# Expert choice at the start of a layer handed on in parts, and small inputs loaded later, in a two-layer decoder with product-key experts

## The diff under test

Unit 0 and unit 5 no longer choose both heads ahead of the dots. The first eight experts of the first head are computed and signalled first, then the other eight; the second head is chosen in steps behind the dot groups 0 to 3, and the gates are exponentiated and normalised for each head by itself. The choice of unit 1 moves two groups later. GpSimd waits for experts in eights. At the start, only the lower bounds are loaded at once; positions, sinks, norm weights, first key and the two blocks of x wait for the four forget-gate units. The mask multiply in front of the scan becomes a copy of the first column of each chunk into a zeroed tile, and the mask tile goes.

```diff
+LAYER_FIRST, CHOICE_LATER = (0, 5), 2
...
+def gates_of(u, h1):
+
+    return h1 if u == 0 else u + 1 + (h1 if u == 5 else 1)
...
-            for dst, src in ((B.lb_t, lb), (B.pos_i, positions), (sink_t, sinks), (norm_t, norm_w),
-                             (first_t, first_key)):
-                pool.dma_start(dst[:], src).then_inc(small_in, 16)
-            pool.dma_start(h_a[:], x_a).then_inc(rows_in, 16)
-            pool.dma_start(h_b[:], x_b).then_inc(rows_in, 16)
+            pool.dma_start(B.lb_t[:], lb).then_inc(lb_in, 16)
...
+            pool.wait_ge(unit_done, U_Q)
+            for dst, src in ((B.pos_i, positions), (sink_t, sinks), (norm_t, norm_w), (first_t, first_key)):
+                pool.dma_start(dst[:], src).then_inc(small_in, 16)
+            pool.dma_start(h_a[:], x_a).then_inc(rows_in, 16)
+            pool.dma_start(h_b[:], x_b).then_inc(rows_in, 16)
...
-                if first % TOPK == 0:
-
-                    pool.wait_ge(expert_ready, 2 * u + first // TOPK + 1)
+                if first % 8 == 0:
+
+                    pool.wait_ge(expert_ready, 4 * u + first // 8 + 1)
...
-            def exp_gates(u):
-                act.wait_ge(gate_in, u + 1)
-                act.activation(B.gate[:, u, :], B.gate[:, u, :], ACT.Exp).then_inc(gate_exp, 1)
+            def exp_gates(u, h0, h1):
+                act.wait_ge(gate_in, gates_of(u, h1))
+                g = B.gate[:, u, h0 * TOPK:h1 * TOPK]
+                act.activation(g, g, ACT.Exp).then_inc(gate_exp, 1)
...
-            exp_gates(0)
+            exp_gates(0, 0, 1)
...
-                if u < A_UNITS and i == LAST_PAIRS:
-                    exp_gates(u + 1)
+                if g == 1:
+                    exp_gates(0, 1, 2)
+                if u < A_UNITS and i == LAST_PAIRS + (CHOICE_LATER if u == 0 else 0):
+                    exp_gates(u + 1, 0, 2)
...
-            exp_gates(5)
+            exp_gates(5, 0, 1)
             for g in range(5 * NG, 6 * NG):
                 gelu(g)
+                if g == 5 * NG + 1:
+                    exp_gates(5, 1, 2)
...
-            dve.wait_ge(small_in, 16 * 5)
+            dve.wait_ge(lb_in, 16)
...
+            own(dve.memset(B.first[:], 0.0))
...
-                    own(dve.tensor_tensor(chunks(B.first[:]), chunks(f),
-                                          B.mask_first[:].unsqueeze(1).broadcast_to([P, NCH, CHUNK]), ALU.mult))
+                    own(dve.tensor_copy(chunks(B.first[:])[:, :, 0:1], chunks(f)[:, :, 0:1]))
...
+            dve.wait_ge(small_in, 16 * 4)
...
-            def top_pairs(u, h0):
-                h1 = h0 + 1
+            def pair_sums(u, h0):
                 v4 = B.val[:].rearrange("p (h c) k -> p h c k", c=2)
                 own(dve.tensor_tensor(
                     B.cand[:, h0, :].rearrange("p (a b) -> p a b", a=TOPK),
                     v4[:, h0, 0, :].unsqueeze(2).broadcast_to([P, TOPK, TOPK]),
                     v4[:, h0, 1, :].unsqueeze(1).broadcast_to([P, TOPK, TOPK]), ALU.add))
-                top16(B.top_s, B.top_j, B.cand, B.cand_cut, range(h0, h1))
+
+            def pair_gates(u, h0):
+                h1 = h0 + 1
                 last = dve.tensor_tensor(
                     B.gate[:, u, :].rearrange("p (h k) -> p h k", h=2)[:, h0:h1], B.top_s[:, h0:h1],
                     B.top_s[:, h0:h1, 0:1].broadcast_to([P, 1, TOPK]), ALU.subtract)
-                if h1 == 2:
+                if h1 == 2 or u in LAYER_FIRST:
...
+            def top_experts(u, h0, a=0, b=TOPK):
                 h1 = h0 + 1
-                k = slice(h0 * TOPK, h1 * TOPK)
-                j = B.top_j[:, h0:h1].rearrange("p h k -> p (h k)")
+                k = slice(h0 * TOPK + a, h0 * TOPK + b)
+                j = B.top_j[:, h0, a:b]
...
+                                         B.key_sel[:, 1, k], ALU.mult, ALU.add).then_inc(expert_ready, (b - a) // 8)
+
+            def top_first(u):
+
+                pair_sums(u, 0)
+                own(dve.max(B.top_s[:, 0, 0:8], B.cand[:, 0, :]))
+                dve.max_index(B.top_j[:, 0, 0:8], B.top_s[:, 0, 0:8], B.cand[:, 0, :])
+                own(dve.match_replace(B.cand_cut[:, 0, :], B.top_s[:, 0, 0:8], B.cand[:, 0, :], LOWEST))
+                top_experts(u, 0, 0, 8)
+                own(dve.max(B.top_s[:, 0, 8:16], B.cand_cut[:, 0, :]))
+                own(dve.max_index(B.top_j[:, 0, 8:16], B.top_s[:, 0, 8:16], B.cand_cut[:, 0, :]))
+                pair_gates(u, 0)
+                top_experts(u, 0, 8, 16)
+
+            def top_gates(u, h0, h1):
+                dve.wait_ge(gate_exp, gates_of(u, h1))
+                g = B.gate[:, u, :].rearrange("p (h k) -> p h k", h=2)[:, h0:h1]
+                own(dve.tensor_reduce(B.gsum[:, h0:h1], g, AX, ALU.add))
+                own(dve.reciprocal(B.gsum[:, h0:h1], B.gsum[:, h0:h1]))
+                own(dve.tensor_tensor(g, g, B.gsum[:, h0:h1].unsqueeze(2).broadcast_to([P, h1 - h0, TOPK]),
+                                      ALU.mult))
...
+            def second_head(u, i):
+
+                if i == 0:
+                    top_gates(u, 0, 1)
+                    top_keys(u, 1)
+                elif i == 1:
+                    top_pairs(u, 1)
+                elif i == 2:
+                    top_experts(u, 1)
+                elif i == 3:
+                    top_gates(u, 1, 2)
+
+            top_keys(0, 0)
+            top_first(0)
             dve.wait_ge(hA_ready, 1)
             for g in range(5 * NG):
                 u, i = divmod(g, NG)
                 if g == A_UNITS * NG:
                     dve.wait_ge(h_spread, 1)
                 dot_group(g, hps_a if u < A_UNITS else hps_b)
-                if g == 0:
-                    top_gates(0)
-                else:
+                if g:
                     weight_group(g - 1)
+                if u == 0:
+                    second_head(0, i)
                 if u < A_UNITS:
 
-                    if i in CHOICE:
-                        step, head = CHOICE[i]
+                    at = i - CHOICE_LATER if u == 0 else i
+                    if at in CHOICE:
+                        step, head = CHOICE[at]
                         {"keys": top_keys, "pairs": top_pairs, "experts": top_experts}[step](u + 1, head)
-                    elif i == GATES:
-                        top_gates(u + 1)
+                    elif at == GATES:
+                        top_gates(u + 1, 0, 2)
...
-            top_by_head(5)
-            top_gates(5)
+            top_keys(5, 0)
+            top_first(5)
             dve.wait_ge(h_spread, 2)
             for g in range(5 * NG, 6 * NG):
                 dot_group(g, hps_1)
                 if g > 5 * NG:
                     weight_group(g - 1)
+                second_head(5, g - 5 * NG)
...
```

More of the change, by code:

```diff
@@ L177, in build @@
              ("past", [P, HEADS], F32), ("first", [P, SEQ], F32), ("tmp", [P, SEQ], F32),
-             ("mask_att", [P, P], I32), ("mask_first", [P, CHUNK], F32), ("lb_t", [P, 2, HEADS], F32),
+             ("mask_att", [P, P], I32), ("lb_t", [P, 2, HEADS], F32),
              ("lb_m", [P, HEADS], F32), ("lb_f", [P, HEADS], F32), ("lb_1", [P, HEADS], F32),
@@ L228, in build @@
         decays, kl_turned, kl_read = sem("decays"), sem("kl_turned"), sem("kl_read")
+        lb_in = sem("lb_in")
         att_raw, att_ready, past_sum, past_set, delta, state_ready = (
@@ L363, in _ @@
             own(pool.tensor_copy(B.mask_att[:], B.ones[:]))
-            own(pool.memset(B.mask_first[:], 1.0))
-            own(pool.affine_select(out=B.mask_first[:], in_=B.mask_first[:], compare_op=ALU.is_equal,
-                                   fill=0.0, base=0, pattern=[[1, CHUNK]], channel_multiplier=0))
             for k in range(HALF):
@@ L1308, in top_pairs @@
                     B.top_s[:, h0:h1, 0:1].broadcast_to([P, 1, TOPK]), ALU.subtract)
-                if h1 == 2:
+                if h1 == 2 or u in LAYER_FIRST:
                     last.then_inc(gate_in, 1)
-            def top_experts(u, h0):
+            def top_pairs(u, h0):
+                pair_sums(u, h0)
+                top16(B.top_s, B.top_j, B.cand, B.cand_cut, range(h0, h0 + 1))
+                pair_gates(u, h0)
+            def top_experts(u, h0, a=0, b=TOPK):
                 h1 = h0 + 1
-                k = slice(h0 * TOPK, h1 * TOPK)
-                j = B.top_j[:, h0:h1].rearrange("p h k -> p (h k)")
+                k = slice(h0 * TOPK + a, h0 * TOPK + b)
+                j = B.top_j[:, h0, a:b]
                 dve.tensor_scalar(B.j_int[:, 0, k], j, 4, None, ALU.logical_shift_right)
@@ L1321, in top_experts @@
                     own(dve.tensor_tensor(
-                        B.pick[:, k], iota[:, 0:TOPK].unsqueeze(1).broadcast_to([P, TOPK, TOPK]),
-                        B.j_f[:, c, k].unsqueeze(2).broadcast_to([P, TOPK, TOPK]), ALU.is_equal))
+                        B.pick[:, k], iota[:, 0:TOPK].unsqueeze(1).broadcast_to([P, b - a, TOPK]),
```

(6 more changed lines are left out.)

## What the kernel has to compute

```python
def _peer(h, w_pq, sub_keys, u_tab, v_tab):
    q = (xf @ w_pq).reshape(T, 8, 2, 128)
    s = einsum('thcd,hckd->thck', q, sub_keys)          # 128 scores for each half key
    s1, i1 = top_k(s[:, :, 0], 16); s2, i2 = top_k(s[:, :, 1], 16)
    cand = s1[..., :, None] + s2[..., None, :]          # 256 sums
    top_s, j = top_k(cand, 16); idx = take(i1 * 128 + i2, j)
    gate = softmax(top_s)
    a = einsum('td,thkd->thk', x, u_tab[idx])           # rows of 1024 floats
    return einsum('thk,thkd->td', gate * gelu(a), v_tab[idx])

# forget gates of HGRN2, in chunks of 32 tokens
fg = lb + (1 - lb) * sigmoid(f); b = cumsum(log(fg)) inside each chunk
```

## The kernel as it stood

| | |
|---|---|
| time, median of 3 | 873.65 us (872.16 to 875.67) |
| the profiled execution's own time | 879.19 us |
| span of its slowest core (core 1); all cores | 877.5 us; 865.2 to 877.5 us |
| busy: TensorE, VectorE, GpSimd, ScalarE | 66%, 57%, 42%, 11% |
| HBM traffic over the span | 292 GB/s |
| chain that ended last, DMA share | 41% |

### One profiled run, no edit

How to read it: one execution, slowest core, us unless ns; L and a number is a source line. 1 busy time by engine, 2 the same in 40 slices (tenths; PEclk the granted TensorE clock), 3 DMA queues, 4 the chain that set the end, 5 groups by cost and what they waited for, 6 DMA issues and landing times.

```text
span 877.5 us, 8080 instructions; the slowest of 8 cores (865.2 to 877.5 us)
## 1 busy us (share of the span) xinstructions
PE 578.6 (66%) x2824; PEld 315.2 (36%) x2824; DVE 501.6 (57%) x1324; ACT 99.3 (11%) x218; POOL 372.9 (42%) x415
## 2 busy tenths in 40 slices
PE   5999999749779777766766747765336578422323
PEld 3987976515335433222222212221002255200000
DVE  1799435858555586546764568554643521663534
ACT  1331131010100010000100001000100031110000
POOL 3000000536546564654655646556563300356550
PEclk9999899869979999987998989787557698755555
DMA  8997335689999999999999999999999999779994
GB/s 235 340 325 262 128 145 195 206 269 305 322 315 317 327 323 327 318 335 318 325 325 298 314 333 320 318 319 322 327 330 303 290 332 257 293 252 316 333 334 172
DMA packets 65640, 257.20 MB, mean 293 GB/s; under 512 B 7312, under 2 KB 7456, under 8 KB 60608
## 3 DMA queue, kind: packets, MB, share of 16 engines
q0 software_dynamic: 55648, 202.02, 70.8%
q1 hardware_dynamic: 9952, 54.66, 19.1%
HBM read 256.52 MB, written 0.13 MB: 292 GB/s over the span
## 4 chain that ended last, share of the span: by engine, by line
DMA 41%; PE 22%; DVE 12%; POOL 10%; issue 8%; another core or an unknown queue 5%; SPq 1%; ACT 1%; POOLq 0%; DVEq 0%
DMA v_rows<-v_dram,expert 19%; DMA u_rows<-u_dram,expert 14%; PE ps L728 10%; DMA raw<-stream_dram 7%; POOL v_rows L377 5%; POOL u_rows L377 5%; PE ps L422 3%; PE ps L435 2%; DVE u_rows L1351 2%; DVE tmp L1096 2%; PE ps L732 1%; PE ps L493 1%; PE ps L677 1%; DVE lo L267 1%
## 5 line engine op out<-in xcount | busy, mean ns | idle before, releaser
L1351 DVE SCALAR_TENSOR_TENSOR u_rows<-u_rows,ps 128x1024 f32<-128x1024 f32 x192 | 232.5, 1220 | 226.1 <-DMA u_rows<-u_dram,expert 149.4
L728 PE MATMUL ps<-v_rows,weight 128*128 128x512 f32 x512 | 271.1, 678 | 129.6 <-DVE weight L1364 64.6
L377 POOL DMA_INDIRECT u_rows<-u_dram,expert x192 | 182.6, 951 | 225.0 <-DVE expert L1328 142.1
L377 POOL DMA_INDIRECT v_rows<-v_dram,expert x192 | 181.3, 944 | 184.7 <-PE ps L728 83.9
L728 PEld LDWEIGHTS ps<-v_rows,weight 128*128 128x128 f32 x512 | 104.5, 215 | 289.5 <-issue 187.8
L732 PE MATMUL ps<-v_rows,weight 128*32 128x256 f32 x512 | 65.0, 613 | 129.4 <-DVE weight L1364 63.0
L732 PEld LDWEIGHTS ps<-v_rows,weight 128*32 128x32 f32 x512 | 14.1, 139 | 179.6 <-DMA v_rows<-v_dram,expert 115.2
L967 ACT ACTIVATE gelu<-dot 128x2 f32<-128x2 f32 x96 | 19.5, 203 | 496.6 <-DVE u_rows L1351 382.2
L422 PE MATMUL ps<-xT_t,raw 128*128 128x160 f32 (+1 forms) x288 | 44.6, 316 | 0.0
L422 PEld LDWEIGHTS ps<-xT_t,raw 128*128 128x128 f32 x288 | 42.8, 197 | 1.3 <-issue 0.4
L1364 DVE TENSOR_SCALAR weight<-ident,gelu,gate 128x128 f32<-128x128 f32 x128 | 40.1, 364 | 0.0
(11 more groups left out here) (286 smaller groups left out, 588.8 us busy)
## 6 DMA issues: line engine op xcount, KB each, us to landing
raw<-stream_dram SPq DMA_DIRECT2D x45, 1024.0 KB, 17.2
u_rows<-u_dram,expert POOLq DMA_INDIRECT x192
v_rows<-v_dram,expert POOLq DMA_INDIRECT x192
ln_par<-ln_dram SPq DMA_DIRECT2D x4, 512.0 KB, 11.9
keys_t<-keys_dram SPq DMA_DIRECT2D x2, 1024.0 KB, 13.9
xT_t<-xT_dram SPq DMA_DIRECT2D x4, 256.0 KB, 7.5
raw<-stream_dram SPq DMA_DIRECT2D x2, 512.0 KB, 9.7
ln_par_b<-ln_b_dram SPq DMA_DIRECT2D x4, 256.0 KB, 17.6
```

The costliest lines, as they stand in the source:

```text
L377: pool.indirect_dma_start(to[:, n % ROWS, :], None, table, bass.IndirectOffsetOnAxis(ap=B.expert[:, u, k:k + 1], axis=0)).then_inc(arrived ...
L728: last = pe.matmul(acc[:, f], B.weight[:, n % ROWS, :], row[:, f], start=first, stop=end, skip_group_check=True)
L1351: dve.scalar_tensor_tensor(r, r, 1.0, h, ALU.mult, ALU.mult, accum_out=B.dot[:, u, k:k + 1]).then_inc(dots, 1)
```

## Timing with the edit

Run time went down by 0.68%.

The changed kernel takes 866.03 us (median of 11 runs, 863.2 to 870.79) against 873.17 us of the kernel before: ratio 0.9932, 95% interval 0.991 to 0.9954. The ratio is taken from the fast runs alone and makes 5.9 us, with an interval of 4.0 to 7.9 us, where the plain difference of the two medians is 7.1 us. In a later measurement it took 866.14 us against 873.93 us: 0.9911 (0.9878 to 0.9944).

A forecast was written before the change was run, and what follows sets the result against it. It took VectorE's starting chain, which TensorE waits for, and the last layer's bare head choice as bounding, with nothing counted in the first layer. Gains of 2.2 + 1.5 + 5 = 8.7 us gave 865.0 us, range 858.5 to 872.

The forecast's parts named there:

- the start: VectorE's forget-gate chain from 30.6 us to the split weights TensorE waits for: 3.7 us, from copy and loads.
- the last layer: Bare head choice in layer 1: 2.5 us plus about 4, less contention with the second half's weights, so 5 us.
- the first layer: Layer 0 counted as nothing: 2.5 us won in front are paid when the second head's choice follows the gates.
- the copy of 8 columns: First step per head on VectorE's forget-gate chain: about 0.15 us instead of 0.43, 8 x 0.28 = 2.2 us.
- the loads that no longer come ahead of the weights: x_a and x_b (640 KB) in front of the first streamed weights: worth 2.4 us at 266 GB/s, 1.5 counted.
- The earlier first gather: Last layer: expert indices for eight instead of sixteen skip selection work, so the first gather comes about 2.5 us earlier.
- the closed gap: Last layer: GpSimd's 7.83 us wait with six full row buffers should mostly close; about 4 us before contention.
- The forecast's rival: First layer: ScalarE's wait stays at 182 us, 11 us of choice delay row buffers; 8 to 12 us lost, about 876.

## Looking back

### Why the prediction was right, and where its terms were off

The changed kernel was forecast at 865.0 us, from 3.7 us at the start, 5 us in the last layer and nothing in the first; it took 866.03 us, 5.9 us less than before by the ratio. The direction and the places were right. The gain was set too high, 8.7 us against 5.9 (4.0 to 7.9): the start brought a little more than forecast, the last layer less, and the first layer cost the slowest core something. That the time came out only 1 us off is in part luck: 5.9 us below the 873.65 us from which the forecast started would be 867.7 us.

**The start is the main cause.** The forecast gave it 2.2 us for the copy of 8 columns in place of a multiply of 256 and 1.5 us for the loads that no longer come ahead of the weights. With the start alone changed the kernel takes 0.9955 of its time before, 3.9 us less, and its average core is 5.2 us faster. With the start put back and all of the expert choice kept, the time is that of before: ratios 1.0015 and 1.0008 on two chips, in the second case 8.3 us above the changed kernel beside it (5.9 us for the average core). So without the start the slowest core keeps none of the gain, though the average core keeps 2.7 us of it.

The copy was sized rightly: 0.17 to 0.18 us against 0.43, and the chain from the first weight split to the last became 1.9 us shorter (2.2 forecast). The load was the mis-sized term: 2.4 us by its bytes and discounted to 1.5. In the four traces of kernels that load the inputs first, the first split starts at 24.7 us on the average core, in the seven of kernels that load them behind it starts at 21.9: 2.8 us. Single pairs scatter, from 1.5 us (24.1 against 22.6, on one chip) to 3.4 us (25.1 against 21.7, the two kernels of this case). So the discount was the error, and the full price by bytes would have been near. The 352 packets of GpSimd's queue took 9.2% of the 16 engines' first 30 us, which is 2.8 us too. The Trainium skill, page "DMA: Bandwidth & Descriptors", section "Issuing engines are not separate DMA queues", says that transfers issued by different engines run on the same 16 DMA engines and interleave; the trace agrees, since SyncE's weights on core 1 moved 7.31 MB in those 30 us before and 9.18 MB after, once GpSimd's 0.67 MB were gone (averaged over the eight cores, 7.4 and 8.5 MB).

**The last layer: the right direction, and too large a size.** The forecast had the first gather 2.5 us earlier, and the gap of 7.83 us, in which GpSimd waited with full row buffers for the dots, mostly closed, for 5 us in all. With layer 1 put back the kernel loses 4.0 us (ratio 0.9978 against 0.9932, measured apart). Added to the start alone, on one chip, the change brings 3.2 us (0.9955 to 0.9918) and 2.5 us for the average core.

Handing the experts on early is not enough by itself. With the first eight still handed on early, but the second head chosen ahead of the dots, the kernel is 4.9 us slower than the changed one beside it (871.08 against 866.14 us), and its ratios on two chips, 0.9964 and 1.0011, are not clearly better than the 0.9978 with layer 1 put back whole. An earlier first gather by itself fills the buffers sooner and then waits.

The traces say where the gain lies, and it is not where the forecast had most of it. Averages over the eight cores, in us:

| the choice of layer 1 | traces | last gather of layer 0 to first of layer 1 | first gather of layer 1 to the end |
|---|---|---|---|
| both heads in full ahead of the dots | 3 | 68.2 | 118.7 |
| first eight early, second head ahead of the dots | 2 | 67.8 | 120.4 |
| first eight early, second head between the dots | 6 | 66.3 | 118.5 |

The earlier first gather brings 1.9 us (68.2 - 66.3), near its 2.5. Behind it nothing is won: 118.7 against 118.5 us, within the scatter of single traces of some 1 us. On the one chip that has traces of both kinds the two differences are 1.9 and -0.3 us. What the dots between the choices do is to keep the 1.9 us, where the eight handed on alone lose as much again behind the first gather (120.4). So the term that was put too high is the closed gap, 5 - 2.5 = 2.5 us. The gap closed on some cores only. On core 1 the first dot came 4.5 us behind the first gather, and 18.2 us before; on core 0, GpSimd still waited 10.26 us for a row, 10.47 before. There the gates come late. Timelines of core 0, changed kernel, VectorE and GpSimd:

```profile
755.72 0.17 DVE L1366 TENSOR_REDUCE gsum<-gate 128x1 f32<-128x16 f32 x1 [11.38 <-ACT gate L955]
...
761.42 0.95 POOL L385 DMA_INDIRECT u_rows<-u_dram,expert  x1 [10.26 <-DVE u_rows L1378]
```

No run placed the second head between the dots without handing on eight early, so what that half brings by itself is not shown.

**The first layer: nothing gained, for the reason named, and on the slowest core somewhat worse than nothing.** The forecast was that VectorE chose the second head while it waited for ScalarE anyway, so that the choice moved behind the gates costs what the earlier gather wins. With unit 0, the first unit of layer 0, put back the kernel takes 866.14 us, ratio 0.9918, the changed one 0.9932 and 0.9911. Adding unit 0's change to the start alone, on one chip, moves the time from 869.68 to 873.51 us, 3.8 us (ratios 0.9955 and 0.9978). So the cost to the slowest core lies between nothing and 4 us. For the average core the forecast's balance holds (860.0 to 859.5 us): in the four traces from that chip, two with the new unit 0 and two with the old, the first gather comes 1.7 us earlier behind the last weight split and the gathers of layer 0 take 2.9 us longer. But the slowest core stands further above the average one: 6.6 to 7.7 us in the kernels with the old unit 0, and 8.6 to 11.2 us in those with the new one.

The traces say which cores those are. In the changed kernel, the timeline of ScalarE and VectorE on core 5, where nothing is late, has the second query copy at 154.82 us and the gates summed at 160.59:

```profile
154.82 0.44 ACT L970 ACTIVATE q_t<-ps 128x320 f32<-128x320 f32 x1 [3.91 <-PE ps L430]
...
160.59 0.17 DVE L1366 TENSOR_REDUCE gsum<-gate 128x1 f32<-128x16 f32 x1 [4.01 <-ACT gate L955]
```

On core 3, the slowest, the same timelines of the same kernel, with TensorE and GpSimd:

```profile
151.76 2.47 PE L430 MATMUL ps<-hT,raw 128*128 128x160 f32 x17
...
166.75 0.44 ACT L970 ACTIVATE q_t<-ps 128x320 f32<-128x320 f32 x1 [16.39 <-remote]
...
174.68 0.17 DVE L1366 TENSOR_REDUCE gsum<-gate 128x1 f32<-128x16 f32 x1 [18.47 <-ACT gate L955]
...
180.69 0.94 POOL L385 DMA_INDIRECT u_rows<-u_dram,expert  x1 [15.61 <-DVE u_rows L1378]
```

TensorE's matmuls for this copy are all recorded, and end at 154.23 us (151.76 + 2.47); ScalarE copies at 166.75. VectorE waits 18.47 us for the gates, with the second head unchosen, and GpSimd 15.61 us for a free row. The windows of core 3 (us; busy time of PE, PEld, DVE, ACT, POOL; clock, DMA share, GB/s), changed kernel:

```profile
160.00:170.00 10.00, 2.76 (x9) 1.54 (x10) 0.00 (x0) 0.44 (x1) 4.00 (x5) 0.50 1.00 324
170.00:180.00 10.00, 2.48 (x8) 1.20 (x8) 5.05 (x24) 3.58 (x5) 0.00 (x0) 0.50 0.24 86
180.00:190.00 10.00, 8.54 (x14) 3.70 (x15) 9.59 (x29) 3.19 (x5) 4.64 (x5) 0.68 0.54 158
```

and the same windows with unit 0 put back:

```profile
160.00:170.00 10.00, 4.68 (x16) 2.25 (x15) 4.81 (x11) 0.00 (x0) 7.84 (x9) 0.50 0.96 279
170.00:180.00 10.00, 0.50 (x1) 0.50 (x2) 3.82 (x10) 3.80 (x6) 1.11 (x3) 0.50 0.92 316
180.00:190.00 10.00, 10.00 (x20) 4.10 (x19) 9.79 (x40) 0.41 (x2) 5.34 (x6) 0.80 0.82 213
```

With the new choice VectorE is idle in the first of the three windows and the DMA engines move 86 and 158 GB/s in the next two; with the old one they move 316 and 213. That core moved 20.5 MB in the 80 us after its first gather, against 25.2 MB on core 5, and its gathers of layer 0 took 537.3 us against 519.8. With unit 0 put back, core 3 also waits for the gates, 10.99 us, but has the second head chosen by then: 22.8 MB and 530.9 us.

The forecast's rival was this wait at its full price, 8 to 12 us. The wait happens, on three of the eight cores in both traces of the changed kernel, and the time of the kernel is that of its slowest core. That it costs less is in keeping with the wait of before: VectorE waited 11.2 and 11.6 us on cores 1 and 3 then, and 14.2 and 18.5 us now, so that only 3.0 and 6.9 us are new. The forecast read this wait on one core, core 1, where it grew by the less.

**What stays open.** The start put back costs 8.3 us, the start alone brings 3.9 us; for the average core the two agree (5.9 and 5.2 us), so the rest lies in how far the slowest core stands off, or in the scatter, since the 3.9 us have an interval of 1.9 to 6.0 and the 8.3 us one of some 3 us either way. No run took it apart. Nor was it tried why ScalarE is late on some cores: the late copies fall while the first gathers fill the DMA engines, and no record shows what they wait for. On core 3 no packet of the queues that fetch instructions ran between 152 and 168 us, so the trace gives no sign of a fetch that ended the wait.

### What to carry to other kernels

Before work is handed on earlier to a queue with few buffers, look at what frees the buffers: an earlier first gather pays only when the first consumer comes earlier as well. Work that hides in a wait is free where it is; moved behind the wait it is paid, and here most on the cores where the wait was longest, so read the wait on every core and not on one or on the average. A gap that one engine shows is worth what the stage behind it gets shorter, and not its own length: here the gap closed on some cores and the stage stayed at 118.5 us. Small and late-needed inputs belong behind the first weights, whichever engine issues them; here they cost 2.8 us, no less than their bytes.

### What the runs showed of the hardware

- The same program, with the same work on every core, had ScalarE idle for 3.9 us ahead of its second query copy on core 5, and for 12.6 and 16.4 us on cores 1 and 3, in the same run, at the moment when the gathers begin. Before the change the wait of VectorE that follows from it was 0 us on four cores and 5.6 to 11.6 us on the other four; after it, 3.5 to 5.0 us on five and 9.9 to 18.5 us on three. In all eleven traces the cores on which this wait exceeds 4.1 us lie on one die, that is one half of the chip: among cores 0 to 3 in six traces, among cores 4 to 7 in five, and always on the same die for one chip.
- Copying 8 columns on VectorE took 0.17 to 0.18 us, a multiply over 256 columns 0.43 us. The Trainium skill, page "VectorE: DVE Perf Modes", section "The TRN2 errata — SBUF-src ops pay a fixed extra latency per instruction", says that such operations carry a fixed cost per instruction; the trace agrees, 32 times fewer columns taking 40% of the time.
- With all eight cores gathering, the steady part of layer 0's expert stage (200 to 650 us) moves 317 to 329 GB/s per core in all eleven traces, whatever the order of the choice. The Trainium skill, page "HBM Reference", section "Specifications (TRN2)", gives some 358 GB/s for each of the two cores that share a memory; the measured rates lie below it.
